# Second half of the query projection in plain float32 from raw weights, and a new schedule of dots

**Trace summary.** One profiled execution on the slowest core, in us unless ns is written; L12 is line 12 of the kernel. 1 busy time (PEld: TensorE's weight loads), 2 busy tenths in 40 slices (PEclk: granted clock), 3 DMA queues, 4 the chain that ended last, 5 costly groups with the idle time before them and its releaser, 6 DMA issues.

```text
span 1783.2 us, 20596 instructions
## 1 busy us (share of the span) xinstructions
PE 1574.5 (88%) x7020; PEld 1165.1 (65%) x7020; DVE 1300.6 (73%) x2421; ACT 546.8 (31%) x1337; POOL 707.3 (40%) x598
## 2 busy tenths in 40 slices
PE   3998999988997999999997999997999989999800
PEld 2787877776876999888886888885444434444300
DVE  5766456677455598999997789898566656666798
ACT  2442245534623642111113888884000000000001
POOL 1000111100001565633566566566644445444672
PEclk7999999999998999999998999999999999999955
DMA  8424421234421544999999999999999999999994
GB/s 325 164 95 151 159 74 57 78 109 163 169 95 48 179 157 181 408 367 357 367 383 363 327 363 369 339 358 334 387 409 409 409 412 409 409 409 409 409 401 188
DMA packets 126280, 499.18 MB, mean 280 GB/s; under 512 B 15456, under 2 KB 15840, under 8 KB 115808
## 3 DMA queue, kind: packets, MB, share of 16 engines
q0 software_dynamic: 75776, 269.52, 39.2%
q1 hardware_dynamic: 50400, 228.35, 33.6%
HBM read 492.04 MB, written 4.72 MB: 279 GB/s over the span
## 4 chain that ended last, share of the span: by engine, by line
DVE 34%; DMA 25%; PE 23%; ACT 6%; issue 4%; POOL 3%; DVEq 3%; ACTq 1%; SPq 0%
DMA ring<-in_up,idx 20%; DVE ring L1453 7%; DVE accum L1662 6%; PE bank L746 5%; PE bank L494 5%; PE bank L495 5%; PE bank L496 5%; DMA ring<-in_down,idx 4%; POOL ring L1687 3%; PE bank L733 2%; DVE acc_ada L1111 2%; DMA raw<-in_ada 1%; ACT whi L781 1%; DVE top_i L1490 1%; DVE top_i L1475 1%
## 5 line engine op out<-in xcount | busy, mean ns | idle before, releaser
L759 PE MATMUL bank<-stream,wmat 128*128 128x512 f32 x1024 | 443.7, 596 | 13.7 <-DMA stream<-in_up 7.0
L746 PE MATMUL bank<-h2T,stream 128*128 128x256 f32 x2048 | 451.6, 380 | 0.0
L1662 DVE SCALAR_TENSOR_TENSOR accum<-ring,share,accum 128x1024 f32<-128x1024 f32 x256 | 328.9, 1285 | 165.1 <-DMA ring<-in_up,idx 159.4
L1687 POOL DMA_INDIRECT ring<-in_down,idx x256 | 330.1, 1290 | 237.9 <-DVE pre L1453 184.5
L746 PEld LDWEIGHTS bank<-h2T,stream 128*128 128x128 f32 x2048 | 385.6, 190 | 50.6 <-issue 0.3
L759 PEld LDWEIGHTS bank<-stream,wmat 128*128 128x128 f32 x1024 | 195.9, 192 | 260.9 <-issue 246.2
L1687 POOL DMA_INDIRECT ring<-in_up,idx x256 | 263.8, 1030 | 233.1 <-DVE accum L1662 193.2
L1453 DVE CUSTOM_DVE_ANT_0 ring<-ring,h2row 128x1024 f32<-128x1024 f32 x256 | 306.0, 1220 | 42.0 <-DMA ring<-in_down,idx 38.6
L494 PE MATMUL bank<-hT_hi,whi 128*128 128x512 f32 (+1 forms) x640 | 232.1, 363 | 22.1 <-DVE hT_lo L1164 11.8
L495 PE MATMUL bank<-hT_lo,whi 128*128 128x512 f32 (+1 forms) x640 | 225.5, 352 | 0.0
L496 PE MATMUL bank<-hT_hi,wlo 128*128 128x512 f32 (+1 forms) x640 | 225.4, 352 | 0.0
(11 more groups left out here) (212 smaller groups left out, 1668.2 us busy)
## 6 DMA issues: line engine op xcount, KB each, us to landing
stream<-in_downT SPq DMA_DIRECT2D x128, 512.0 KB, 6.7
stream<-in_up SPq DMA_DIRECT2D x128, 512.0 KB, 6.8
raw<-in_ada SPq DMA_DIRECT2D x24, 1024.0 KB, 5.6
raw<-in_w_query SPq DMA_DIRECT2D x16, 1024.0 KB, 4.9
raw<-in_w_xp SPq DMA_DIRECT2D x4, 1024.0 KB, 6.0
raw<-in_w_gateA SPq DMA_DIRECT2D x4, 1024.0 KB, 4.8
raw<-in_w_branchP SPq DMA_DIRECT2D x4, 1024.0 KB, 4.8
raw<-in_w_q SPq DMA_DIRECT2D x4, 1024.0 KB, 4.7
```

The source lines that it names most:

```text
L746: last = pe.matmul(bank[:, 4 + i % 2, 0:DT], stream[:, i % RING, k * P:(k + 1) * P], h2T[:, k, GB * P:S], start=(k == 0), stop=(k == KT - 1))
L759: last = pe.matmul(bank[:, 2 * tb + half, :], wmat[:, i, tb * P:(tb + 1) * P], stream[:, (ET + i) % RING, half * S:(half + 1) * S], start= ...
L1662: dve.scalar_tensor_tensor(accum[:, b, :], ring[slot][:, :], share[:, b, k:k + 1], accum[:, b, :], ALU.mult, ALU.add).then_inc(sum_done, 1)
L1687: pool.indirect_dma_start(out=ring[slot][:, :], out_offset=None, in_=table, in_offset=bass.IndirectOffsetOnAxis(ap=idx[:, b, k:k + 1], axi ...
```

**Starting point.**

| what | value |
|---|---|
| median of 3 runs | 1782.59 us |
| time of the profiled execution | 1784.95 us |
| its span | 1783.2 us |
| busy: PE, DVE, ACT, POOL | 1574.5, 1300.6, 546.8, 707.3 us |
| moved by DMA | 499.18 MB, mean 280 GB/s |
| PE clock granted, mean | 0.951 |

**Computes.**

```python
h2 = rms_norm(x, norm_ffn_gain[l]) * (1.0 + scale_f) + shift_f
q = (hf @ w_query).reshape(T, PEER_HEADS, 2, PEER_HALF)
s = jnp.einsum('thpd,pkd->thpk', q, sub_keys).astype(jnp.float32)
sv, si = lax.top_k(s, PEER_TOPK)
...
top_s, top_pos = lax.top_k(cand, PEER_TOPK)
g = jax.nn.softmax(top_s, axis=-1)
...
u = down[ib]
pre = jnp.einsum('td,thkd->thk', hb, u).astype(jnp.float32)
w = (gb * jax.nn.gelu(pre, approximate=False)).astype(hb.dtype)
return jnp.einsum('thk,thkd->td', w, up[ib])
```

**Modification.** Half B gets its products from one plain float32 matmul each, with `raw` as weights and `h2T` as moving operand. Its `whi`, `wlo`, `hT_hi` and `hT_lo` are no longer made; the shift of `h2T` (`h2_shift(1)`) moves from chunk 5 to chunk 3 of half A, and SP reuses a raw slot of half B when PE has used it. The dots are scheduled anew: 134 (119) ahead of the routing matrices, 251 (243) by the end of the last one.

```diff
-MORE_DOTS = 2
+MORE_DOTS = 3
-EARLY_DOTS = 119
-LATE_DOTS = 243
-POOLED = 16
-ROUTE_PER_DOT = 1.1
+EARLY_DOTS = 134
+LATE_DOTS = 251
+POOLED = 8
+ROUTE_PER_DOT = 0.96
...
-                    if n - RAW_SLOTS in POOL_ITEMS:
+                    if n - RAW_SLOTS >= AT["w", QUERY_B]:
+                        w_done(sp, STREAM[n - RAW_SLOTS][1])
+                    elif n - RAW_SLOTS in POOL_ITEMS:
...
-            sp.wait_ge(ahi_ready, N_OP["norm2"] + 2 * KT)
+            sp.wait_ge(part_ready, 24 + 2 * KT)
...
-                pe.wait_ge(hi_ready, n + 1)
-                pe.wait_ge(lo_ready, n + 1)
+                if n >= QUERY_B:
+                    raw_arrived(pe, AT["w", n])
+                else:
+                    pe.wait_ge(hi_ready, n + 1)
+                    pe.wait_ge(lo_ready, n + 1)
...
+                            if stage == "queryB":
+                                if c == 0 and m == 0:
+                                    pe.wait_ge(h2_ready, KT + k + 1)
+                                last = pe.matmul(bank[:, BANK[t], 0:HT], raw_w(n)[:, k, m * P:(m + 1) * P],
+                                                 h2T[:, k, HT:S], start=(k == 0), stop=(k == KT - 1))
+                                continue
...
             def whi_make(n):
-                if n >= len(CHUNKS):
+                if n >= QUERY_B:
                     return
...
                     if (stage, c) == ("queryA", 3):
-                        h2_high(1)
-                    if (stage, c) == ("queryA", 5):
                         h2_shift(1)
...
-                for k in range(KT):
+                for k in range(KT if half == 0 else 0):
                     lo_part(hT_lo[:, k, toks], h2T[:, k, toks], hT_hi[:, k, toks],
...
                 if g >= URING:
                     pool.wait_ge(sum_done, g - URING + 1)
+                elif not at_slot[slot]:
+                    pool.wait_ge(gmm, DT // 4)
                 else:
                     pool.wait_ge(dot_done, at_slot[slot][-1] + 1)
```

More of the change, by code:

```diff
@@ L434, in layer, with w_done @@
         QUERY = FIRST["queryA"]
+        QUERY_B = FIRST["queryB"]
         N_MEAN = dict(norm1=0, norm2=1)
+        def w_done(eng, n):
+            stage, c = CHUNKS[n]
+            last = {"pool": 7, "v": c * TB + TB - 1}.get(stage, 2 * c + 1)
+            eng.wait_ge(tile_ready, TILE_AT[stage, last] + 1)
         @block.sync
@@ L696, in _ @@
                                 pe.wait_ge(alo_ready, N_OP["ya"] + k + 1)
+                            if stage == "queryB":
[4 more added lines that the diff above has]
+                                continue
                             toks = slice(0, S)
-                            if stage in HALF:
-                                toks = slice(HALF[stage] * HT, (HALF[stage] + 1) * HT)
+                            if stage == "queryA":
+                                toks = slice(0, HT)
                                 if c == 0 and m == 0:
-                                    pe.wait_ge(alo_ready, N_OP["norm2"] + HALF[stage] * KT + k + 1)
+                                    pe.wait_ge(alo_ready, N_OP["norm2"] + k + 1)
                             last = mm3(bank[:, BANK[t], 0:toks.stop - toks.start], wh[:, k, m * P:(m + 1) * P],
@@ L764, in _ @@
             pe.sem_inc(psum_done, 1)
[L766 to L770, removed]
         @block.scalar
@@ L935, in h2_shift @@
                 for k in range(KT):
-                    act.wait_ge(alo_ready, N_OP["norm2"] + half * KT + k + 1)
+                    if half == 0:
+                        act.wait_ge(alo_ready, N_OP["norm2"] + k + 1)
+                    else:
+                        act.wait_ge(part_ready, 24 + KT + k + 1)
                     act.activation(h2T[:, k, toks], h2T[:, k, toks], ACT.Identity,
@@ L1436, in norm2 @@
                                              rms1[:, toks], ALU.mult, ALU.mult).then_inc(part_ready, 1)
-                for k in range(KT):
+                for k in range(KT if half == 0 else 0):
                     lo_part(hT_lo[:, k, toks], h2T[:, k, toks], hT_hi[:, k, toks],
-                            N_OP["norm2"] + half * KT + k + 1, modc[:, 24 + k:25 + k])
+                            N_OP["norm2"] + k + 1, modc[:, 24 + k:25 + k])
             norm2(0)
```

**Forecast.** A DVE chain was taken to set `w_ready`, with DMA at 410 GB/s bounding the rest. Terms +3 - 3.5 - 10.2 - 2 = -12.7 us gave 1772.2, for the median 1769.9, say 1770; range 1760 to 1780.

**Effect.** The kernel now needs 0.54% less time.

The changed kernel takes 1773.82 us in the median of five runs (1772.19 to 1775.67), the kernel before 1782.59 beside it (1779.64 to 1784.25). The ratio is 0.9946, its 95% interval 0.9934 to 0.9958: 9.6 us less (7.5 to 11.8). The profiled execution is the run of 1773.82, with a span of 1772.0 us against 1783.2 before, 11.2 us less.

The account below looks back on a forecast made before the run.

Parts of the forecast that it names:

- Row numbers: Routing of half A: four DVE operations freed of POOL's `wlo` (17.3 us) plus an earlier start (2.5), 19.8 us earlier.
- Half B on PE: Float32 matmuls of half B: down stream starts 5.8 us later, at 700.3, covered by PE's stall before the first quad.
- First quad: First one-hots: earlier row numbers against fifteen more dots (18.7 us) and slower arrivals, +3 us, near 976.4, stall 7.8.
- The 2 us for uneven arrivals: Part of the first-quad term: 2 us added to the 18.7 us of dots ahead of the one-hots.
- Spread: Down stream with routing matrices: 117 dots instead of 124 lessen DVE's lateness at its end, -3.5 us.
- Behind `w_ready`: From `w_ready` to the end: eight dots fewer left, -10.2 us, and a smaller gap before the up gathers, -2.
- the ramp: Slow DMA right behind `w_ready`, a loss of 6.7 us before POOL's first up gather: -2 us of it won.
- Sum: All terms: -12.7 us against the profiled execution, giving 1772.2, or 1769.9 for the median.
- DMA gave 382 GB/s in the routing stretch: Rival, routing stretch: DMA gives no more than 376 GB/s, dots stay at 2.39 us, 1789 us; chance 0.06.
- that rival: Rival, routing of half A: the long DVE operations stay, row numbers only 2.5 us earlier, 1787 us; chance 0.03.
- the third rival: More than reckoned: DVE reaches one-hots with PE, the up-gather gap closes; down to -28 us, half the surplus 1762; chance 0.08.

Follow-up runs that it names:

- experiment 3: The changed kernel, with POOL again doing two unused subtractions during each chunk of half B, beside the routing of half A: 1793.69 us, ratio 1.005.
- experiment 4: The changed kernel with the last chunk of half B multiplied twice, 6.9 us more of PE: 1775.18 us, ratio 0.9954.
- experiment 7: The changed kernel with the up gathers starting at slot 4 instead of slot 0: 1771.3 us, ratio 0.9938.
- experiment 5: The changed kernel with four dots fewer just ahead of the one-hots, 130 there and 254 by `w_ready`: 1763.22 us, ratio 0.9896.
- experiment 1: The kernel before with float32 half B but the old schedule of dots (119 and 243): 1781.92 us, ratio 0.9994.

**Why the prediction was right.**

*Row numbers* (forecast 676.6): 677.10. The cause, POOL's remainders, is shown for operations with two inputs by experiment 3, which adds 19.7 us again, though in part at other operations; for the two casts it rests on their times before and after.

*Half B on PE* (down stream at 700.3, at no cost): 700.43, chunks 7.80 us apart. That the stall covers it is shown by experiment 4, up to some 1.7 us of 6.9.

*First quad* (976.4, stall 7.8): 977.65 and 10.50. Here a term was mis-sized. From row numbers to first quad the dots added 300.55 - 276.97 = 23.6 us where the working has 18.7 + 2 + 2.1 = 22.8 (1.7 x 0.524 / 0.408 is 2.2), and the row numbers are 0.5 late; that makes +4.25 instead of +3. The 2 us for uneven arrivals fell short: DVE waited 16.9 us for gathers in this time (13 times) against 11.5, of the 5.4 more 3.4 at the very first one. The working does not count that the first gathers meet the first tiles of the down stream (last section). The whole miss of 1.25 us is no larger than the difference between two executions of one program (experiment 7). The stall is longer than forecast because PE reached it 4.4 us later than before, not 5.8.

*Spread* (-3.5): 260.7 us from first quad to `w_ready` instead of 263.9, so -3.2. DVE waited 6.4 us for gathers there instead of 15.5; part of that came back as waits for ACT, 19.8 us against 14.0.

*Behind `w_ready`* (-12.2): -12.3. The table above bears out that this goes by the dots left. The split of the term, 1.28 us a dot and 2 for the ramp, is not separated by the runs: they show 1.6 a dot in all. An estimate from the stretches fits it: against 410 GB/s the one behind `w_ready` lost 41.6 x 45 / 410 = 4.6 us instead of 6.7, so 2.1, and 10.2 + 2.1 = 12.3.

*Sum* (-12.7): 4.25 - 3.2 - 12.3 = -11.2 in the profiled executions, -9.6 by the ratio. The sum was 1.5 too large by the first and 3.1 by the second, and most of the first is the term of the first quad. For the median the working gave 1769.9, and 1773.82 came, inside 1760 to 1780. Of the 3.9 us, 1.5 are the sum; the rest is the 2.4 by which the profiled execution before lay above its median, which the forecast took off, while the one after is its median.

*The rivals.* DMA gave 382 GB/s in the routing stretch, where the working asked for 386; the pace came to 265.00 / 116.5 = 2.27 us a dot (233 records, two for a dot) instead of the wanted 2.24. The operations did not stay long; what the prediction says for that rival, that each is the first of its kind, does not hold for start_f, which has two short ones ahead of it. PE's stall did not close (10.50), so the surplus of the third rival did not come by itself; experiment 5 took part of it by moving dots.

What the prediction did not see is the joint at tile 70. Its working adds earlier row numbers and more dots as if DVE's chain ran free up to the one-hots. In the changed kernel neither engine waits there: ACT begins the exponentials at 944.18, and DVE asks for them at 949.08, behind its last dot. That is luck as far as the working goes: the change's dots take up about what the row numbers give. With fewer dots, in experiment 1, 16.66 us of the working end in that wait, and 4.63 of them at most would have reached the first quad.

**What to carry to other kernels.**

Here time won on one engine counted only as far as the next place where another engine's list fixed the order; ask of each earlier result who waits there, and put work ahead of that place to use it. Where the end of a kernel is paced by DMA, count the transfers still to come at the start of that stretch, and move them to a stretch in which DMA has room: here four dots fewer at 409 GB/s, and seven more done at 335 GB/s, were worth about as much again as the change (0.9896 against 0.9946). A long operation whose twin is short, and which is over when another engine's operation is over, may be held by that engine rather than be slow of itself; putting such an operation back, as in experiment 3, tells which.

**What the runs showed of the hardware.**

How far POOL's hold on DVE reaches: in experiment 3 a subtraction on POOL held products, sums and comparisons with two inputs in SBUF, in bf16 and in float32, from 128 to 2048 elements a row (0.29 to 4.45 us, 1.23 to 5.38, 2.29 to 6.46), and let the searches pass; in the kernel before two casts were long beneath one (0.36 to 4.77, 0.22 to 4.63). One POOL operation of 4.5 to 4.9 us beneath a chain of short DVE operations cost the chain 4.2 to 4.3 us in experiment 3, whatever operation it caught.

The first gather behind the row numbers was issued at 677.67 and its dot began at 686.07, 8.4 us later; before, 697.00 and 702.05, 5.05 us. In experiment 1 it was 7.7, in experiment 3, with late row numbers again, 5.7. It goes with the time of the row numbers. One thing that differs, in SP's timeline before and with the change, is how far ahead of it the first tiles of the down stream are issued:

```profile
665.78 2.32 SPq L475 DMA_DIRECT2D stream<-in_downT  x3
...
675.81 2.68 SPq L485 DMA_DIRECT2D stream<-in_downT  x3
```

With the change they are issued 1.9 us ahead of the first gather; before, 31 us ahead of it, and DMA stood all but still from 676 to 696. Four tiles are 2.1 MB, at 410 GB/s 5.1 us, of which 3.2 would still lie ahead of that gather (an estimate); 3.35 us is what it takes longer. No run kept the tiles away from it.
